# Remainders of the odd weight tiles on GpSimd, those of the even ones on VectorE

### What does this kernel compute?

```python
xn = rms_norm(x, mix_norm[i])
proj = xn @ w_in[i]
(aq, ak, av, bq, bk, bv, c_qkv, c_a, c_b, c_z, g_a, g_b, g_c) = jnp.split(proj, split_at, axis=-1)
out_a = sliding_window_sink_attention(...)   # 8 heads of 128
out_b = stick_breaking_attention(...)        # 8 heads of 128
out_c = gated_delta_net(...)                 # 8 heads of 128, causal conv + silu ahead of it
merged = (jax.nn.sigmoid(g_a) * (out_a @ w_branch_a[i])
          + jax.nn.sigmoid(g_b) * (out_b @ w_branch_b[i])
          + jax.nn.sigmoid(g_c) * (out_c @ w_branch_c[i]))
x = x + merged @ w_out[i]
x = x + hierarchical_moe(rms_norm(x, ffn_norm[i]), ...)
x = x + jax.nn.sigmoid(rms_norm(x, ple_norm[i]) @ w_ple_gate[i]) * (p[i] @ w_ple_proj[i])
```

### What was edited?

The remainders of tiles with odd `s` go from VectorE's queue to GpSimd's, where each is made in four instructions of 512 columns; those of even `s` stay on VectorE, in one instruction of 2048. TensorE waits for each engine's own count (`w_lo`, `v_lo`). The units of the stages after the heads keep their remainders on VectorE.

```diff
@@ -102,7 +102,7 @@
 
         for b in range(PAIRS):
             base[f"ufull{b}"] = (f"full{b}", 16 * (1 + 2 * NH))
-        base["u_hi"], base["u_lo"] = ("w_hi", PRO + 8 * NH), ("v_lo", PRO + 8 * NH - 2)
+        base["u_hi"], base["u_lo"] = ("w_hi", PRO + 8 * NH), ("v_lo", 4 * NH + 1)
         for b in PL_PIECE:
             base[f"plfull{b}"] = (f"mfull{b}", 16 * (NE // 2 if b < 2 else NE))
 
@@ -447,6 +447,20 @@
             pool.drain()
             pool.tensor_tensor(abl[:], abw, abh[:], ALU.subtract).then_inc(sem("ab_parts"), 1)
 
+            def lo_pieces(p, t):
+
+                pool.wait_ge(*event("w_hi", t + 1))
+                for k in range(0, KT, 4):
+                    i = pool.tensor_tensor(wl[p][:, k:k + 4, :], slot[p][:, k:k + 4, :], wh[p][:, k:k + 4, :], ALU.subtract)
+                i.then_inc(sem("w_lo"), 1)
+
+            for s in range(1, 8, 2):
+                lo_pieces(s % PAIRS, s + PRO)
+            with pool.Fori(1, NH) as h:
+                for s in range(1, 8, 2):
+                    lo_pieces(s % PAIRS, 8 * h + s + PRO)
+            lo_pieces(1, 8 * NH + 1 + PRO)
+
 
         @block.tensor
         def _(pe):
@@ -513,7 +527,8 @@
                 s = q // 4
                 if q % 4 == 0 and not (isinstance(h, int) and 8 * h + s < 2):
                     pe.wait_ge(*event("raw", 8 * h + s - 1))
-                m = tile(bank[s % 2][:, 0:S], s % PAIRS, 8 * h + s + PRO, ("v_lo", 8 * h + s + PRO - 1), q % 4, 4)
+                m = tile(bank[s % 2][:, 0:S], s % PAIRS, 8 * h + s + PRO, ("v_lo", 4 * h + s // 2 + 3) if s % 2 == 0 else ("w_lo", 4 * h + s // 2 + 3),
+                         q % 4, 4)
                 if q % 4 == 3:
                     m.then_inc(sem("tile_mm"), 1)
 
@@ -671,8 +686,10 @@
                     pe.wait_ge(*event("u_hi", u + 1))
                 for j in range(part * n, part * n + n):
                     x_, w_, t, k = steps[j]
-                    if j == 16:
-                        pe.wait_ge(*event("u_lo", u + 1))
+                    if j == 16 and u == 1:
+                        pe.wait_ge(*event("w_lo", 4 * NH + 3))
+                    elif j == 16:
+                        pe.wait_ge(*event("u_lo", u + 1 if u else 2))
                     m = mm(to[t][:], x_(k0 + k, t), w_[p][:, k, :], start=(first and j < 8 and k == 0),
                            stop=(last and j >= 16 and k == 3))
                 if part == parts - 1:
@@ -1361,7 +1378,7 @@
                 if i >= 2:
                     dve.wait_ge(*event("diag_mm", i - 1))
                 diag(i)
-                if i % 2 == 0:
+                if i in (2, 6):
                     lo((5 + i // 2) % PAIRS, 5 + i // 2)
                 if i >= 1:
                     j = i - 1
@@ -1491,17 +1508,14 @@
                     ALU.mult, ALU.mult).then_inc(sem("head"), 1)
                 lo(9)
 
-            lo(1, 9)
             for j in range(4):
                 tap(j, 1)
                 if j == 1:
                     lo(2, 10)
-            lo(3, 11)
             silu(1)
             lo(0, 12)
-            lo(1, 13)
             with dve.Fori(1, NH) as h:
-                mix(h, lambda j: tap(j, h + 1), lambda: silu(h + 1), lambda s: lo(s % PAIRS, 8 * h + s + PRO))
+                mix(h, lambda j: tap(j, h + 1), lambda: silu(h + 1), lambda s: lo(s % PAIRS, 8 * h + s + PRO) if s % 2 == 0 else None)
 
             def unit_lo(u):
                 dve.wait_ge(*event("u_hi", u + 1))
```

### Where does the old version spend its time?

The page is one execution under the profiler, slowest core; times in us unless marked ns, Lnnn a source line. Parts: engine busy times, 40 slices in busy tenths (PEclk is TensorE's granted clock), DMA queues, the critical chain, the costliest instruction groups (busy, mean ns, idle before and its releaser), DMA issues.

```text
span 2256.9 us, 41597 instructions
## 1 busy us (share of the span) xinstructions
PE 1864.2 (83%) x17594; PEld 1403.3 (62%) x17595; DVE 909.1 (40%) x1435; ACT 697.1 (31%) x945; POOL 26.7 (1%) x44
## 2 busy tenths in 40 slices
PE   5999989999988999999897777666766666666699
PEld 5898888888876888888775444333333333333367
DVE  2464464455444554545443333222222222222274
ACT  3355355446544433334332001000000000000063
POOL 4000000000000000000000000000000000000000
PEclk9999999999999999999998999988889898988899
DMA  8444334434422555555585999999999999999973
GB/s 158 131 131 112 101 103 112 112 100 105 129 93 75 186 189 195 194 186 189 207 318 204 399 426 424 426 427 427 427 425 426 427 426 426 427 425 426 427 283 105
DMA packets 258896, 592.98 MB, mean 263 GB/s; under 512 B 31514, under 2 KB 171034, under 8 KB 225306
## 3 DMA queue, kind: packets, MB, share of 16 engines
q1 hardware_dynamic: 258842, 592.19, 70.4%
HBM read 590.07 MB, written 2.10 MB: 262 GB/s over the span
## 4 chain that ended last, share of the span: by engine, by line
PE 47%; DMA 33%; ACT 7%; DVE 5%; issue 4%; SPq 2%; DVEq 2%; ACTq 1%
DMA ring<-in_w_e_down 32%; PE bank L676 20%; PE bank L483 8%; PE bank L857 4%; PE bank L915 4%; ACT wh L969 3%; DVE wl L1314 2%; PE bank L830 2%; ACT ring L969 2%; PE bank L591 1%; DVEq L1290 1%; SPq L284 1%; ACT L969 1%; PE bank L816 1%; DMA ring<-in_w_in 1%
## 5 line engine op out<-in xcount | busy, mean ns | idle before, releaser
L969 ACT ACTIVATE wh<-ring 128x2048 fp32r<-128x2048 f32 x156 | 298.5, 1913 | 250.9 <-DMA ring<-in_w_in 126.7
L830 PE MATMUL bank<-ring,mo 128*32 128x128 f32 x6144 | 215.7, 301 | 134.6 <-DMA ring<-in_w_e_up 115.4
L830 PEld LDWEIGHTS bank<-ring,mo 128*32 128x32 f32 x6144 | 187.6, 121 | 179.7 <-DMA ring<-in_w_e_up 144.7
L969 ACT ACTIVATE mo<-bank 128x256 f32<-128x256 f32 (+3 forms) x201 | 68.3, 348 | 741.0 <-PE bank L844 311.3
L1508 DVE TENSOR_TENSOR wl<-ring,wh 128x2048 fp32r<-128x2048 f32 x86 | 197.1, 2292 | 233.8 <-ACT wh L969 233.8
L857 PE MATMUL bank<-ring,mo 128*32 128x512 f32 x1024 | 162.9, 770 | 88.1 <-DMA ring<-in_w_e_down 82.9
L1314 DVE TENSOR_TENSOR wl<-ring,wh 128x2048 fp32r<-128x2048 f32 x68 | 155.4, 2287 | 56.1 <-ACT wh L969 55.3
L483 PE MATMUL bank<-xl,wh 128*128 128x256 f32 x1088 | 164.3, 300 | 4.6 <-POOL xl L441 4.6
L483 PE MATMUL bank<-xh,wh 128*128 128x256 f32 x1088 | 163.7, 298 | 3.2 <-ACT xh L969 3.2
L1677 DVE TENSOR_TENSOR x_tok<-x_tok,bank 128x512 f32<-128x512 f32 x256 | 158.1, 679 | 0.0
L483 PEld LDWEIGHTS bank<-xl,wh 128*128 128x128 f32 x1088 | 147.5, 201 | 9.3 <-POOL xl L441 4.8
(11 more groups left out here) (339 smaller groups left out, 2361.8 us busy)
## 6 DMA issues: line engine op xcount, KB each, us to landing
ring<-in_w_e_down SPq DMA_DIRECT2D x64, 2048.0 KB, 26.1
ring<-in_w_e_up SPq DMA_DIRECT2D x64, 2048.0 KB, 26.3
ring<-in_w_in SPq DMA_DIRECT2D x116, 1024.0 KB, 5.5
ring<-in_w_e_gate SPq DMA_DIRECT2D x32, 2048.0 KB, 30.6
xnT<-in_w_e_gate SPq DMA_DIRECT2D x16, 2048.0 KB, 29.6
mo<-in_w_e_gate SPq DMA_DIRECT2D x16, 2048.0 KB, 33.9
ring<-in_w_out SPq DMA_DIRECT2D x16, 1024.0 KB, 5.2
ring<-in_w_ple_gate SPq DMA_DIRECT2D x8, 2048.0 KB, 14.6
```

The source lines that it names most:

```text
L830: m = mm(bank[b][32 * j:32 * j + 32, 0:P], xw[:, 8 * (i % 2) + k, :], m_gu[piece][:, k, j * P:j * P + P], start=(i % 2 == 0 and k == 0), s ...
L969: return act.activation(out, in_, func, **kw)
```

### What were the times without the change?

| | |
|---|---|
| median of 3 runs | 2256.16 us |
| the profiled execution | 2259.04 us, span 2256.9 us |
| PE busy | 1864.2 us (83%) |
| PEld busy | 1403.3 us (62%) |
| DVE busy | 909.1 us (40%) |
| ACT busy | 697.1 us (31%) |
| POOL busy | 26.7 us (1%) |

### What did the forecast say?

TensorE was taken to bound the heads, busy 133 to 139 us of every 150. Waits of 2.5 us by 7 heads gave 17 us, less some 4 us: 13 us gained, 2243 us, 8 in 10 between 2234 and 2256.

### Faster or slower?

Faster: a run takes 1.0% less time than it did.

The changed kernel takes 2232.71 us (median of 4 runs, 2232.25 to 2233.43) against 2256.09 us (4 runs, 2253.94 to 2257.86): ratio 0.9897, 95% interval 0.988 to 0.9914, 23.4 us less. Forecast were 2243 us, 2234 to 2256.

What follows compares the result with a forecast made beforehand.

Steps and rivals of the forecast that it cites:

- That TensorE bounds the heads and that the place of a remainder counts, not VectorE's load: In the heads TensorE is busy 133 to 139 us of every 150; VectorE, half idle, matters by queue position, not sum.
- 1.66 us a head for the eighth tile's remainder: Loop heads: this remainder holds the first recurrent chunk's copy until 490.2, so TensorE's 1.66 us wait for it goes.
- 0.6 us for the fourth tile's remainder: Loop heads, before softmax masking: remainder ends at 457.33, the score matmul masking needs at about 456.7; 0.6 us gained.
- 0.3 us for the remainder among the squaring rounds: Squaring rounds of each loop head: moving the remainder that stands there gives back perhaps 0.3 us.
- The 1.8 us a head that the forecast read for the waits in the rounds: Squaring rounds of each loop head: TensorE's waits for VectorE there were put at about 1.8 us.
- The sum of the waits, 2.5 us a head and 17 us in all: Seven loop heads: the waits removed from TensorE's path come to 2.5 us by 7 heads, 17 us.
- 4 us taken off for VectorE work that meets a piece of GpSimd's, and for waits further on: Deduction of some 4 us for two-operand VectorE work meeting GpSimd's pieces and for waits that reappear later.
- GpSimd is fast enough, 10 us or more ahead of TensorE: A GpSimd remainder lasts 4.80 us, 1.2 us a piece, yet is ready 10 us or more before TensorE's third product.
- The gain reaches the end: After the heads: TensorE's stages, then the expert stream, begin as much earlier, so 13 us is gained at the end.
- The way to the other side: Two-SBUF-operand VectorE operations held by whole 1.2 us pieces, three or four a head: 28 us lost, 2267 us; slower 0.12.

### Why the direction was right and the size wrong

The change gained 23.4 us (ratio 0.9897, 0.988 to 0.9914), and the forecast was 13 us: faster, as said, and outside the range.

The main cause has two parts of like size. About 16.6 us come from waits of TensorE that the moved remainders, two of the four above all, caused behind themselves on VectorE's queue: a loop head at full clock went from 75.80 to 73.43 us, seven times. In the two traces some 14 us more are TensorE's clock: in the heads of the kernel before the granted clock fell to half for 3.4 us just behind nine of the fourteen larger waits, which costs 1.57 us each time, and in those of the changed kernel never. About 5 us were given back further on. That adds up to the 25.2 us between the two traces; the timed executions differ by 23.4 us, so the typical part of the clock is some 2 us smaller.

- **That TensorE bounds the heads and that the place of a remainder counts, not VectorE's load.** Right. With 8.9 us of idle work put on VectorE where it waits anyway, a head still took 73.43 us and the kernel 2230.9 us; with VectorE held 2.3 us in the eighth remainder's old place alone, a head went back to 75.13 us and the kernel to 2243.9 us.
- **1.66 us a head for the eighth tile's remainder, which held the copy of the first recurrent chunk (the copy that TensorE's chunk wait is for).** Right: with this one alone on GpSimd a head took 74.13 us, 1.67 less.
- **0.6 us for the fourth tile's remainder, ahead of the softmax masking.** Right as a wait: with this one alone on GpSimd a head took 75.26 us, 0.54 less. Wrong as its price. That kernel took 2244.6 us against 2257.7 for the kernel before timed beside it, 13.1 us less, more than the eighth's alone gave (10.7 us), because the wait for the softmax scaling fell from 2.06 to 1.65 us and the falls of the clock behind it went. With VectorE held for 2.3 us in this remainder's old place and all else as changed, the wait was 2.06 us again, six falls were back in seven heads and the kernel took 2243.8 us. **This is the step that failed:** the forecast priced a wait by its own length and had no term for the clock, though PEclk in the heads of the kernel before was 0.95, 0.99 and 0.97 in windows of 150 us. The missing term is some 12 to 14 us.
- **0.3 us for the remainder among the squaring rounds.** Less: the second and the sixth tile's remainders together (the sixth is the one among the rounds) gave 75.26 - 75.13 = 0.13 us a head. The 1.8 us a head that the forecast read for the waits in the rounds took in one of 2.9 us in the last head; in six loop heads they are 8.1 us, 1.35 a head.
- **The sum of the waits, 2.5 us a head and 17 us in all.** Right: 2.37 us a head, 7 x 2.37 = 16.6 us. The forecast's own terms add up to 2.56 us a head and 17.9 us; it rounded down.
- **4 us taken off for VectorE work that meets a piece of GpSimd's, and for waits further on.** Wrong in its first part, which cost nothing on TensorE's path. The two-operand multiplication by the upper mask, which runs amid GpSimd's pieces for the fourth tile (362.82 us, between 360.40 and 365.65), took 426 ns before and 425 after. What got longer were one-operand `TENSOR_SCALAR` instructions from SBUF, one tap in three pieces a head, off TensorE's path. The second part is about as large as what was lost further on, 5 us, but by luck: what was lost there came with a lower clock (below). These are groups of VectorE's instructions before (after the bar: busy us, mean ns, idle):

```profile
L1389 DVE TENSOR_SCALAR ring<-raw_dn,hc 128x256 f32<-128x256 f32 x18 | 5.3, 350 | 0.5
...
L1427 DVE TENSOR_TENSOR ring<-ring,upper 128x256 f32<-128x256 f32 x6 | 2.6, 426 | 0.4
```

and after:

```profile
L1406 DVE TENSOR_SCALAR ring<-raw_dn,hc 128x256 f32<-128x256 f32 x18 | 23.2, 1341 | 0.5
...
L1444 DVE TENSOR_TENSOR ring<-ring,upper 128x256 f32<-128x256 f32 x6 | 2.6, 425 | 0.5
```

Each `TENSOR_SCALAR` took 1.0 us longer and lasted about as long as one piece of GpSimd's (1.3 us). That is 3 us a head, and TensorE's waits in the rounds did not grow (8.1 us in six heads before, 7.3 after). The Trainium skill, page "SBUF — State Buffer", section "Who interferes with whom", says that `tensor_scalar` in its two-port mode and GpSimd take one port pair in turn, each for its whole instruction; by that rule, the trace agrees. The same section says that a VectorE instruction with two SBUF inputs contends with a GpSimd instruction that reads SBUF; in the mask multiplication it was not VectorE that lost. GpSimd's four pieces around it took 5.25 us, where those for the other tiles took 5.00 to 5.10.
- **GpSimd is fast enough, 10 us or more ahead of TensorE.** Right: a remainder in four pieces took 5.0 to 5.25 us in the loop heads and was ready 10.9 to 18.1 us ahead of TensorE's first matmul on it (four remainders, 344.77 to 400.43 us), and TensorE never waited for one there.
- **The gain reaches the end.** Nearly. The mixer of the last head took 62.94 us and not 59.47, with TensorE busy 51.38 us and not 48.60, as PEclk was 0.92 and not 0.97; the stages after it took 1.6 us longer. With the extra VectorE load added, that mixer took 59.41 us at 0.97, so this loss is no fixed part of the change. What decides it was not tried, and it stays open.
- **The way to the other side, 28 us lost to VectorE work with two SBUF operands that GpSimd's pieces hold up.** It did not occur. The one such instruction of this size amid the pieces kept its 425 ns, and what was held up had one operand, 3 us a head, off TensorE's path.

What stays open is why a wait brings a fall. Behind 21 softmax waits of 2.06 us in three kernels the clock fell 17 times, behind 35 of 1.65 us in five kernels never; yet behind chunk waits of the same 1.65 us it fell 5 times in 28. So the length of a wait is not all. In the 4.00 us up to the end of a wait TensorE was busy 1.95 us at a softmax wait of 2.06 us (304.01 to 308.01 in the kernel before), and 2.35 us both at a softmax wait of 1.65 us (294.33 to 298.33 in the changed one) and at a chunk wait (331.86 to 335.86 before), so that does not tell the last two apart, and it was not varied by itself. The heads of one trace are also nearly equal, so these counts are fewer separate tries than they look. The Trainium skill, page "TensorE: Matmul & The Clock Gate", section "A second HAM failure mode: psum-queue depth-cycling", tells of another kernel, which cycles through PSUM banks, that short idle times between groups of matmuls make the clock swing between its two levels; the traces here agree in that falls follow 2.06 us waits in heads where TensorE is busy 92%.

### What carries over to other kernels?

Ask of work that can move to an idle engine which instruction stands behind it in its queue and who waits for that one: one remainder of four made 70% of the gain at full clock, and the load of all four put back elsewhere on VectorE cost nothing. Where TensorE is the bound, read the granted clock in windows of a microsecond or two behind each of its waits; a wait that a fall follows costs its length and the fall (here 1.4 to 1.6 us), so that 0.41 us cut from a 2.06 us wait was worth 1.7 us a head. Look at several heads of a loop: equal heads of unequal length are the sign, and the page's row of forty slices read 9 in both kernels here.

### What was not expected of the hardware?

- The granted clock falls to 0.50 for 3.4 us behind waits as short as 1.65 us, in an engine that is busy 92%, and it does so in some heads and not in others of the same loop with the same waits.
- A `TENSOR_SCALAR` of 128x256 in SBUF goes from 350 to 1341 ns while GpSimd works in pieces of 512 columns; a `TENSOR_TENSOR` of the same size with two SBUF operands, amid such pieces too, stays at 425 ns, and GpSimd's four pieces around it take 5.25 us and not 5.0.
- GpSimd's remainder takes 4.80 us in one instruction of 2048 columns (once, at the start of the kernel before) and 5.0 to 5.25 us in four of 512 in the loop heads of the changed one, 1.25 to 1.31 us a piece and not 1.2.
